# Attention heads one tick closer together in the software pipeline, with three gate tiles moved

## The diff under test

The distance from an item's scores to its turn becomes two ticks (it was three), to its values three (four) and to its y four (five), so the loops are one tick shorter. The score tiles have three slots in place of four. In the first block the three gate-free ticks among the first 27 are 17, 19 and 23 in place of 20, 22 and 24, and the selection rounds end in tick 18 in place of 19: they are grouped 3, 3, 2 and 2, 2, 2, 2 in place of 2, 3, 3 and 2, 2, 1, 2, 1. The second block's gate ticks stay.

```diff
--- before.py
+++ after.py
@@ -220,7 +220,7 @@
     return items
 
 
-GATE_TICKS = {1: [t for t in range(27) if t not in (20, 22, 24)],
+GATE_TICKS = {1: [t for t in range(27) if t not in (17, 19, 23)],
               2: list(range(11)) + [15, 17, 19, 21, 23]}
 
 
@@ -244,7 +244,7 @@
 
 def heads_before(items, tick):
 
-    back = [i for i in range(tick % 4, tick, 4) if items[i] and items[i][0] in HEADS]
+    back = [i for i in range(tick % 3, tick, 3) if items[i] and items[i][0] in HEADS]
     return count_upto(items, back[-1], lambda k: k in HEADS) if back else 0
 
 
@@ -322,7 +322,7 @@
         iscore = put("index_scores", [P, 384])
         selmask = put("selection_mask", [P, 384])
         top8 = put("top_eight", [P, 8])
-        sm = put("scores", [P, 4, 384])
+        sm = put("scores", [P, 3, 384])
         aux = put("softplus", [P, 2, 384])
         run = put("stick_sums", [P, 384])
         pts = put("probs_turned", [P, 2, 384])
@@ -334,7 +334,7 @@
         g2 = put("gates_two", [P, 16, SEQ])
         y2 = put("y_two", [P, NT, YT2 * P])
         dup2 = put("window_keys_doubled", [P, NT, 2, P])
-        sm2 = put("scores_two", [P, 4, 384])
+        sm2 = put("scores_two", [P, 3, 384])
         pts2 = put("probs_turned_two", [P, 2, 384])
         rope_tmp2 = put("rope_temp_two", [P, 4, 16 * ROPE2])
         sq2 = put("squares_two", [P, 1024])
@@ -822,7 +822,7 @@
                     pe.wait_ge(now().pt_copied, e - 2)
                 s = (sm if blk == 1 else sm2)
                 for b in range(3):
-                    m = pe.transpose(ps[:, 4 + e % 2, b * P:(b + 1) * P], s[:, tick % 4, b * P:(b + 1) * P], ident)
+                    m = pe.transpose(ps[:, 4 + e % 2, b * P:(b + 1) * P], s[:, tick % 3, b * P:(b + 1) * P], ident)
                 m.then_inc(now().pt_ready, 1)
 
             def item_values(blk, items, tick):
@@ -857,14 +857,14 @@
                 pe.wait_ge(now().proj_copied, 20 if blk == 1 else 12)
                 if blk == 2:
                     pe.wait_ge(now().gain_copied, 2)
-                for tick in range(len(items) + 4):
+                for tick in range(len(items) + 3):
                     g = gate_of(blk, tick)
                     if g is not None:
                         gate_tile(l, blk, walk, g)
                     if tick < len(items) and items[tick]:
                         item_scores(blk, items, tick)
-                    item_turn(blk, items, tick - 3)
-                    item_values(blk, items, tick - 4)
+                    item_turn(blk, items, tick - 2)
+                    item_values(blk, items, tick - 3)
 
             def turn_y(blk, tiles, heads):
 
@@ -1129,7 +1129,7 @@
             def item_softmax(blk, items, tick):
 
                 kind, h = items[tick]
-                s = (sm if blk == 1 else sm2)[:, tick % 4, :]
+                s = (sm if blk == 1 else sm2)[:, tick % 3, :]
                 bank = SCORE_BANKS[tick % 2]
                 if kind in ("fox", "dsa", "swa", "moba"):
                     e = count_upto(items, tick, lambda k: k in ("fox", "dsa", "swa", "moba"))
@@ -1146,7 +1146,7 @@
 
                 if 0 <= tick < len(items) and items[tick] and items[tick][0] == "sb":
                     act.wait_ge(now().stick_ready, count_upto(items, tick, lambda k: k == "sb"))
-                    s = sm[:, tick % 4, :]
+                    s = sm[:, tick % 3, :]
                     act.activation(s, s, ACT.Exp).then_inc(now().probs_ready, 1)
 
             def item_early(blk, items, tick):
@@ -1169,9 +1169,9 @@
                         act.activation(kvv[:, :, :].rearrange("p t c -> p (t c)"), ps[:, bank, 0:SEQ],
                                        ACT.Copy).then_inc(now().prep_copied, 1)
                     elif kind == "idx":
-                        if h >= 4:
-                            act.wait_ge(now().index_added, h - 3)
-                        act.activation(sm[:, tick % 4, :], ps[:, bank, 0:384], ACT.Relu).then_inc(now().prep_copied, 1)
+                        if h >= 3:
+                            act.wait_ge(now().index_added, h - 2)
+                        act.activation(sm[:, tick % 3, :], ps[:, bank, 0:384], ACT.Relu).then_inc(now().prep_copied, 1)
                     else:
                         todo = TURNS[blk][h]
                         for q, (i, _, w) in enumerate(todo):
@@ -1205,9 +1205,9 @@
 
             def ticks(l, blk, items, gates, walk, n0):
 
-                for tick in range(len(items) + 4):
+                for tick in range(len(items) + 3):
                     g = gate_of(blk, tick)
-                    item_copy(blk, items, tick - 4)
+                    item_copy(blk, items, tick - 3)
                     stick_exp(items, tick - 1)
                     if g is not None and g % 3 == 0:
                         split_high(l, blk, 1, n0 + g // 3 + 1)
@@ -1618,12 +1618,12 @@
                 dve.tensor_tensor(out, src, r.unsqueeze(2).broadcast_to([P, NT, HD]), ALU.mult).then_inc(now().y_done, 1)
 
             def ticks(l, blk, items, gates, n0):
-                for tick in range(len(items) + 5):
+                for tick in range(len(items) + 4):
                     g, before = gate_of(blk, tick), gate_of(blk, tick - 1)
                     item_late(items, tick - 1)
                     if tick < len(items) and items[tick]:
                         item_early(blk, items, tick)
-                    item_y(blk, items, tick - 5)
+                    item_y(blk, items, tick - 4)
                     if g is not None and g % 3 == 0:
                         split_low(l, blk, 1, n0 + g // 3 + 1)
                     if before is not None and before % 3 == 1 and before < gates - 2:
@@ -1770,9 +1770,9 @@
 
             TOKEN_WORK = {
                 1: {3: tokens1_latent,
-                    12: lambda: top_rounds(0, 2), 13: lambda: top_rounds(0, 3), 14: lambda: top_rounds(0, 3),
-                    15: lambda: top_rounds(1, 2), 16: lambda: top_rounds(1, 2), 17: lambda: top_rounds(1, 1),
-                    18: lambda: top_rounds(1, 2), 19: lambda: (top_rounds(1, 1), finish_selection())},
+                    12: lambda: top_rounds(0, 3), 13: lambda: top_rounds(0, 3), 14: lambda: top_rounds(0, 2),
+                    15: lambda: top_rounds(1, 2), 16: lambda: top_rounds(1, 2), 17: lambda: top_rounds(1, 2),
+                    18: lambda: (top_rounds(1, 2), finish_selection())},
                 2: {1: lambda: tokens2_b(0, False), 3: lambda: tokens2_b(0, True),
                     5: lambda: tokens2_b(1, False), 7: lambda: tokens2_b(1, True)}}
 
```

## The program it belongs to

```python
def hybrid_mixer(...):            # first block, 16 heads of width 64
    (q_a, k_a, v_a, f_a, q_b, k_b, v_b, q_c, c_kv, q_i, k_i, w_i, gates) = split(h @ w_in)
    y_a = forgetting_attention(q_a, k_a, v_a, f_a + b_forget)   # 6 "fox" heads, causal softmax
    y_b = stick_breaking_attention(q_b, k_b, v_b)               # 5 "sb" heads
    y_c = dsa_attention(q_c, k_c, v_c, q_i, k_i, w_i)           # 5 "dsa" heads, top 64 keys by 4 index heads
    g_a, g_b, g_c = split(sigmoid(gates), 3)
    merged = g_a * (y_a @ w_up_fox) + g_b * (y_b @ w_up_sb) + g_c * (y_c @ w_up_dsa)
    return merged @ w_out

def hybrid_layer(...):            # second block
    y_a = swa_attention(q_a, k_a, v_a, sinks) @ w_o_swa         # 8 "swa" heads, window 128
    y_b = moba_attention(q_b, k_b, v_b) @ w_o_moba              # 8 "moba" heads, causal at 256 tokens
    mixed = sigmoid(gate_a) * y_a + sigmoid(gate_b) * y_b
    x = x + gt1 * (mixed @ w_out)
```

## Where the time went without the edit

| | us |
|---|---|
| median of 3 runs | 2099.27 |
| lowest, highest | 2099.22, 2100.01 |
| profiled execution, its own time | 2099.27 |
| its span in the trace | 2097.6 |
| TensorE matmuls, busy | 1985.8 (95%) |
| VectorE, busy | 1467.4 (70%) |
| ScalarE, busy | 973.2 (46%) |
| mean granted TensorE clock | 0.974 |

### Its profile

One profiled execution on the slowest core, in us unless ns is written; L12 is line 12 of the kernel. 1 busy time (PEld: TensorE's weight loads), 2 busy tenths in 40 slices (PEclk: granted clock), 3 DMA queues, 4 the chain that ended last, 5 costly groups with the idle time before them and its releaser, 6 DMA issues.

```text
span 2097.6 us, 35804 instructions
## 1 busy us (share of the span) xinstructions
PE 1985.8 (95%) x13668; PEld 1828.9 (87%) x13668; DVE 1467.4 (70%) x2602; ACT 973.2 (46%) x1466; POOL 36.9 (2%) x72
## 2 busy tenths in 40 slices
PE   6999999889999999999889997999899979988998
PEld 6999999879998999899879997898789968887997
DVE  6776467678767776657688776785766668667665
ACT  5334445643335334545644334465444445654443
POOL 0000000000000000000000000000000000000000
PEclk9999999999999999999999998999899989999999
DMA  7774443247763775443147762441345444333553
GB/s 299 278 274 185 160 152 134 79 182 273 275 254 133 282 278 214 158 170 141 71 179 254 279 237 97 181 157 55 126 184 187 184 150 172 110 121 113 191 186 131
DMA packets 76906, 382.15 MB, mean 182 GB/s; under 512 B 8960, under 2 KB 9088, under 8 KB 55552
## 3 DMA queue, kind: packets, MB, share of 16 engines
q1 hardware_dynamic: 67392, 329.78, 42.7%
q0 software_dynamic: 9408, 50.90, 7.0%
HBM read 379.60 MB, written 1.05 MB: 181 GB/s over the span
## 4 chain that ended last, share of the span: by engine, by line
PE 83%; DVE 10%; ACT 4%; issue 2%; DMA 1%; SPq 0%; ACTq 0%; DVEq 0%
PE psum L553 26%; PE psum L554 26%; PE psum L555 25%; DVE weights_low_a L1333 2%; ACT weights_high_a L1001 1%; DVE merge_terms L1809 1%; DVE merge_terms L1814 1%; DVE h_low L1384 1%; PE psum L763 1%; PE psum L850 1%; PE psum L825 1%; PE psum L646 1%; PE psum L754 1%; PE psum L644 1%; PE psum L852 1%
## 5 line engine op out<-in xcount | busy, mean ns | idle before, releaser
L553 PE MATMUL psum<-h_high,weights_high_a 128*128 128x256 f32 x2480 | 714.6, 288 | 17.5 <-DVE h_low L1380 7.5
L554 PE MATMUL psum<-h_low,weights_high_a 128*128 128x256 f32 x2480 | 706.8, 285 | 0.0
L555 PE MATMUL psum<-h_high,weights_low_a 128*128 128x256 f32 x2480 | 706.3, 285 | 0.0
L1333 DVE TENSOR_TENSOR weights_low_a<-raw_a,weights_high_a 128x2048 fp32r<-128x2048 f32 (+1 forms) x232 | 459.9, 1983 | 121.3 <-ACT weights_high_a L1001 118.8
L553 PEld LDWEIGHTS psum<-h_high,weights_high_a 128*128 128x128 f32 x2480 | 479.5, 193 | 33.7 <-issue 13.3
L554 PEld LDWEIGHTS psum<-h_low,weights_high_a 128*128 128x128 f32 x2480 | 480.4, 194 | 7.0 <-issue 1.0
L555 PEld LDWEIGHTS psum<-h_high,weights_low_a 128*128 128x128 f32 x2480 | 479.8, 193 | 0.0
L1001 ACT ACTIVATE weights_high_a<-raw_a 128x2048 fp32r<-128x2048 f32 (+1 forms) x232 | 386.7, 1667 | 128.1 <-PE psum L555 116.0
L1333 DVE TENSOR_TENSOR weights_low_b<-raw_b,weights_high_b 128x1024 fp32r<-128x1024 f32 x224 | 273.4, 1220 | 80.8 <-ACT weights_high_b L1001 80.0
L1001 ACT ACTIVATE weights_high_b<-raw_b 128x1024 fp32r<-128x1024 f32 x224 | 237.6, 1061 | 161.1 <-PE psum L555 161.1
L553 PE MATMUL psum<-weights_high_b,gated_high 128*128 128x512 f32 x608 | 241.2, 397 | 0.0
(11 more groups left out here) (283 smaller groups left out, 2760.6 us busy)
## 6 DMA issues: line engine op xcount, KB each, us to landing
ada_weights<-in_w_ada POOLq DMA_DIRECT2D x64, 768.0 KB, 5.6
raw_a<-in_w_ffn_a_a SPq DMA_DIRECT2D x44, 1024.0 KB, 7.4
raw_a<-in_w_ffn_b_a SPq DMA_DIRECT2D x44, 1024.0 KB, 7.2
raw_a<-in_w_ffn_a SPq DMA_DIRECT2D x64, 512.0 KB, 4.5
raw_b<-in_w_ffn_b SPq DMA_DIRECT2D x64, 512.0 KB, 3.5
raw_a<-in_w_proj_a SPq DMA_DIRECT2D x28, 1024.0 KB, 5.6
raw_a<-in_w_gate_a SPq DMA_DIRECT2D x26, 1024.0 KB, 4.8
raw_b<-in_w_ffn_a_b SPq DMA_DIRECT2D x44, 512.0 KB, 3.6
```

Of the source, the lines that this page charges most:

```text
L553: pe.matmul(out, l_hi, r_hi, start=start, stop=False, skip_group_check=True)
L554: pe.matmul(out, l_hi, r_lo, start=False, stop=False, skip_group_check=True)
L555: return pe.matmul(out, l_lo, r_hi, start=False, stop=stop, skip_group_check=True)
L1333: dve.tensor_tensor(wlo[kind][:, p, 0:width], raw[kind][:, p, 0:width], whi[kind][:, p, 0:width].bitcast(F32), ALU.subtract).then_inc(lo_r ...
```

## Timing with the edit

Change in run time: +0.97%.

| | before | after |
|---|---|---|
| median, us | 2099.64 | 2123.08 |
| lowest, highest | 2099.22, 2101.58 | 2110.89, 2123.74 |
| ratio after to before (95% interval) | | 1.0097 (1.0074 to 1.0121) |
| profiled execution: own time, span | 2099.27, 2097.6 | 2118.35, 2116.7 |
| TensorE, VectorE, ScalarE busy | 1985.8, 1467.4, 973.2 | 1999.5, 1467.8, 973.4 |

The kernel became 1% slower. VectorE and ScalarE are busy for as long as before; TensorE, with the same 13668 matmuls, for 13.7 us longer, which is clock and not work.

A forecast was written before the change was run, and what follows sets the result against it. The prediction took TensorE to bound the kernel and summed 2099.3 + 0.8 (first-block waits) - 1.5 (clock regained) + 1.8 (second-block waits) to about 2100 us. It forecast 2100.0 us, range 2093 to 2105 us.

The forecast's parts named there:

- What changes is where no gate tile stands: First block's head sections: ScalarE's copy order stays, so only where gate tiles are missing changes; plus 0.8 us idle time.
- the term of 0.8 us: First block, both layers together: waits lost at old gate-free ticks and gained at new ones nearly cancel, plus 0.8 us.
- Ticks 17, 19, 20, 22, 23 and 24: First block, per layer: 2.5 and 1.5 us idle at 17 and 19, none at 23; 3.6 us of waits at 20, 22, 24 go.
- The clock: First block: some 1.5 us per layer returns if the following full stretch keeps its clock; half taken, minus 1.5 us.
- The code outside the head sections: Outside the head sections: no term; idle time before the values and a short clock fall are all the change reaches.
- The second block: First full-attention head's values move from tick 19 to gate-free tick 18: one 0.9 us wait per layer, plus 1.8 us.
- The forecast's strongest way to end slower: Ticks 17 and 19 stall 1.5 us more per layer; second-block layers each lose 1.5 us to clock; about 2106 us.

## Afterwards

### Why the prediction was wrong

The forecast was 2100.0 us (2093 to 2105), no measurable change. The kernel took 2123.08 us against 2099.64, a ratio of 1.0097 (1.0074 to 1.0121).

**The main cause.** The shorter distance makes TensorE wait at the early stick-breaking heads, the moved gate tiles make it wait at tick 17, and the clock falls to half behind each of these waits. With only the four early stick-breaking heads at the new distance the kernel was 0.63% slower (0.51 to 0.75%); with only the gate tiles and selection rounds moved 0.21% (0.01 to 0.41%); and the whole change with those four heads put back at their old distance (and four score slots) was 0.46% slower than the kernel before, where it had been 0.97%. In the profiled executions the four head sections took 11.0 us more: 8.2 us more waiting of TensorE, and 3.4 us more at half clock, worth 1.7.

That is not the whole of it. The other 7.4 us lie in code that the change does not touch, and over all runs 16.3 of the 17.8 us by which the mean span grew (2100.7 to 2118.5) stand in (1 - mean clock) x span, the time that half clock takes where TensorE is the limit: 56.9 us before and 73.2 after. The falls inside the head sections explain 1.7 of these 16.3 us, by the profiled executions. So most of the lost clock is outside, and how it follows from the waits is open. Matmuls that nobody reads, put into the four longest waits of each first-block layer, left no half clock in those head sections and brought the clock's part to 59.8 us, 13.4 less (standard error 3), though the kernel had more work; its ratio to the kernel before was 1.0041. Half of that, 6.8 us, is the falls that are gone from those sections.

**The step that failed: "What changes is where no gate tile stands".** The forecast reasoned that ScalarE copies the turned probabilities in order, behind the softmax of the tick before, that the shorter distance leaves this as it was, and so that only the ticks that lose or gain a gate tile matter. The copy did stay behind the work of the tick before. What changed in every tick is how far TensorE has come when it asks for the copy. A stick-breaking head gets its exponential a tick later than the others. In layer 0 of the first block ScalarE takes that of the second head at 309.67 us, then a gate copy, a weight split of 1.90 us and the copies of the turned queries, and the copy of the first head's probabilities at 312.69 us. At the old distance a whole gate tile, 2.9 us, lay before the values of that head, and they did not wait. At the new one TensorE waits 1.11 us for the second head's exponential and 2.45 us for the first head's copy, in both layers. I looked at the ticks where the gate tiles change and took the ticks that keep theirs as covered. The Trainium skill, "TensorE: Matmul & The Clock Gate", section "Architectural detail: the array is 16× 32×32, not 1× 128×128", calls ScalarE's queue strict FIFO; by that rule, and the trace agrees, the copy could not pass the split that was issued ahead of it.

In the forecast's sum this is the term of 0.8 us for added waiting in the first block's two layers. It measured 5.6: 7.3 and 5.7 us before, 9.3 in both after. The early ticks, which the forecast put at nothing, added 2.9 us in each layer.

**Ticks 17, 19, 20, 22, 23 and 24: right.** The forecast was 2.5 and 1.5 us of waiting at ticks 17 and 19, none at 23, and the old waits gone. The trace has 2.83 and 0.99, none, and none. Taken together the late ticks wait 0.8 us less than before in layer 0 and 0.8 more in layer 1.

**The clock: of the wrong sign.** The forecast took 1.5 us back, for a full stretch behind tick 20. The fall at 380 us did go, but one came at 314 us and one at 362 us, so each first-block head section has 6.8 us at half clock where it had 3.4. They came behind stretches in which TensorE was busy for 0.76 of 3 us and 1.07 of 3 us. The forecast did name waits of 2.5 us among the selection rounds and did not charge a fall to them. The Trainium skill, same page, section "What's actually happening", says that an idle array falls back to half rate and that activity releases it; both falls (granted clock 0.50), and their absence once the waits were filled (1.00), agree.

**The code outside the head sections: not in the sum at all.** The forecast held that the waits and a short fall of the clock behind them are all that the change can reach. In the profiled executions the code outside took 7.4 us more. The seam between two feed-forwards at 655 to 672 us had clock 0.70 before and 0.50 after, with TensorE idle for the same 2.55 us of it. All nine runs of the change have a mean clock of 0.962 to 0.970, and the 21 of the kernel before 0.968 to 0.977, so a lower clock does go with the change. That it comes from the waits is not shown: the profiled execution with the four waits filled still had 130 us at half clock outside the head sections, more than the 123 of the change, and the one with only the early stick-breaking heads moved, though it had their waits, had 102, near the 99 of before. Executions also differ here by themselves: the code that runs ahead of the first head section had 17.1 us at half clock before and 3.4 after.

**The second block: right in kind, somewhat small.** One wait of 0.9 us per layer was forecast where a head's values leave a gate tile's tick. The trace has it at 1.52 us:

```profile
1440.30 0.43 PE L850 MATMUL psum<-tokens_two,probs_turned_two 128*128 128x64 f32 x2 [1.52 <-ACT probs_turned_two L1190]
```

The head section without a clock fall went from 78.1 to 79.6 us. The forecast's strongest way to end slower, more waiting at ticks 17 and 19 and a new clock fall in each second-block layer, is not what happened: those two ticks wait 3.8 us where 4.0 were forecast, and the profiled execution has no fall in the second block's head sections, where the one before had one.

### What to carry to other kernels

Before shortening a software pipeline, go through every kind of item and every tick, and compare, for each wait of the limiting engine, when the releaser finishes with how much work the shorter distance leaves before it; items with a longer chain, and ticks in which an in-order engine has something long, decide. Price a wait of two microseconds or more on TensorE with the half clock behind it: here each one in a head section came with 3.4 or 6.8 us at half clock, worth half that. When a small change moves the total by more than its section, look at the mean clock of every run before looking for a second cause, and do not read the part outside from one execution.

### What the runs showed of the hardware

- A wait can cost more than its length. In the head sections of these kernels every wait of TensorE of 2.05 us or more had half clock behind it, or already at its end. Waits of 1.11 and 2.45 us close together were followed by 3.4 us of it. With a wait of 2.83 us it lasted 3.4 us in one kernel and 6.8 in another, so the length of the wait does not set that of the fall.
- After shorter waits the clock fell in some places and not in others. In the kernel before, a wait of 1.25 us had no fall behind it in layer 0 and one of 3.4 us in layer 1. The rows of layer 1:

```profile
1008.00:1012.00 4.00, 2.75 (x18) 2.12 (x18) 3.76 (x15) 2.71 (x6) 0.00 (x0) 0.96 0.27 104
1012.00:1016.00 4.00, 4.00 (x25) 3.87 (x23) 3.93 (x7) 1.42 (x3) 0.00 (x0) 0.61 0.10 31
```

- The clock can be held up by matmuls that compute nothing of use: 56 per layer, some 0.12 us each, kept both first-block head sections at full clock, and over the runs took the clock's part of the span from 73.2 to 59.8 us and the mean clock from 0.965 to 0.972.
- The same code with the same idle time got a different clock: 0.70 and 0.50 at one seam. What in the earlier course sets it stays open.
